# Moving the halves' sum and the weighing within VectorE's order of the late experts

## The chip, the cores and the metric

The kernel runs on one core of a Trainium2 chip. The metric is the device time of one execution in microseconds (us), the median of several. All times below are of that kind or come from one profiled execution.

## The reference

The reference is a model of two blocks on 256 tokens of width 1024, in fp32. The first block has an RG-LRU and convolution mixer and then PEER, the part that matters here. PEER scores 128 x 128 experts for each token and head, chooses 16 for each of 8 heads, and adds up their outputs:

```python
def block(args):
    tb, ib, gb = args
    ue = u_tab[ib]
    act = jax.nn.gelu(jnp.einsum("phkd,pd->phk", ue, tb))
    ve = v_tab[ib]
    return jnp.einsum("phk,phkd->pd", gb * act, ve)
```

The second block is a layer of differential attention with a feed-forward part and a layer of forgetting attention with one.

## The kernel before

The kernel computes PEER densely: the 16384 experts are 128 blocks of 128, and for every block j all 256 tokens are multiplied with the block's part of `u_tab`, put through GELU, weighed with a matrix of weights that is zero where a token did not choose the expert, and multiplied with the block's part of `v_tab`. Below, "expert j" is such a block. The weights of all blocks lie in `arena`. The last 60 blocks have their U product done in earlier stages; the first `LATE` = 68 have both products in the loop of late experts, the subject here.

To keep fp32 accuracy every weight piece (128 x 1024) is split in two: ScalarE copies `raw` to `high`, rounded to fp32r (`take_high`, line 677), and VectorE subtracts it from `raw` to give `low` (`take_low`, line 1367). The pieces pass through rings of `RING` = 4 slots in `raw`, `high` and `low`, in one order for the whole kernel (`Piece`). U and V pieces of the late experts alternate. SP loads a piece with one DMA of 512 KB once `slot_low` says that the low part of the piece four places earlier is done. `ahead(p)` splits the piece four places behind p; on ScalarE it first waits for `slot_done` of p, since TensorE must have finished with that slot. So `ahead(piece_v(j))` splits the V piece of expert j+2, and `ahead(piece_u(j + 3))` the U piece of expert j+5.

Each engine runs its own program in the order written; semaphores tie them. The four programs of step j of the late experts are, for j up to 65 (the U parts up to 64):

- TensorE: wait for `coef_low` of expert j; V product of expert j (`project_out`, 12 matmuls of 128x512, lines 1080 to 1084, into banks 0 to 3); wait for `u_summed` of expert j-1; U product of expert j+3 (`project_in_halves`, 8 pairs of matmuls, lines 1068 and 1070, into bank 4 + (j+3) % 4, which leaves two halves to be added).
- VectorE (before): `weigh(j + 2)` (line 1741, waits for `gelu_ready` of that expert), `ahead(piece_v(j))` (line 1367), `coef_low_part(j + 2)` (line 1377, waits for `coef_high`), `sum_halves(j + 3)` (line 1737, adds the two halves of the U product from the bank; waits for that product, and for `gelu_ready` of expert j+1, whose place in `u_sum` it takes), `ahead(piece_u(j + 3))` (line 1367).
- ScalarE: `gelu_block(j + 2)` (line 858, waits for `u_summed` of expert j+2 and for `coef_low` of expert j), `ahead(piece_v(j))` (line 677), `coef_high_part(j + 2)` (line 866, waits for `coef_ready`, which the weighing gives, and for the V product of expert j), `ahead(piece_u(j + 3))` (line 677).
- SP: the loads of V piece j and U piece j+3, places in the ring as above.

`expert_steps` runs step 0 unrolled, then 16 rounds of a hardware loop of four steps each, then step 65, then the steps of the early experts, which have no U product, sum, GELU or weighing. Ahead of step 0 VectorE runs a short opening: `sum_halves(0)`, `sum_halves(1)`, `weigh(0)`, `weigh(1)`, `coef_low_part(0)`, a piece, `coef_low_part(1)`, `sum_halves(2)`, two more pieces.

Of the kernel before, what the change touches and what calls it, by code (L numbers as in the profile page):

```python
# [72 lines left out]
LATE = NKEYS - EARLY  # L73
# [107 lines left out]
def piece_u(j, it=0):  # L181

    return Piece("expert", j if j < 3 else 2 * j - 2, it, 8)


def piece_v(j, it=0):

    return Piece("expert", 2 * j + 3, it, 8) if j < LATE - 3 else Piece("expert", j + LATE, it, 4)
# [16 lines left out]
def build(nc, x, w_mix, w_gate, w_out, w_query, keys, u_tab, v_tab, diff_qk, diff_v, diff_out,  # L205
# [3 lines left out]
    with ctx:  # L209
# [37 lines left out]
        def halves(b):  # L247

            return bank(b).rearrange("p (h t) -> p t h", h=2)
# [8 lines left out]
        def at(t, start, n):  # L258

            return t[:, bass.ds(start, n)]  # L260
# [1099 lines left out]
        def _(v):  # L1360
# [3 lines left out]
            def take_low(p, n=D):  # L1364

                v.wait_ge(slot_high[p.slot], p.count)
                v.tensor_tensor(cols(low, p, 0, n), cols(raw, p, 0, n), cols(high, p, 0, n).bitcast(F32), ALU.subtract  # L1367
                                ).then_inc(slot_low[p.slot], 1)

            def ahead(p, n=D):  # L1370

                if p.n + RING < TOTAL:
                    take_low(p.later(RING), n)
# [358 lines left out]
            def sum_halves(j, it=0, first=False):  # L1732
                p = piece_u(j, it)
                v.wait_ge(slot_done[p.slot], p.count)
                if not first:
                    v.wait_ge(gelu_ready, it * 4 + (j - 1))
                v.tensor_reduce(u_sum[j % 2], halves(4 + j % 4), AX.X, ALU.add).then_inc(u_summed, 1)

            def weigh(j, it=0):
                v.wait_ge(gelu_ready, it * 4 + (j + 1))  # L1740
                v.tensor_tensor(coef[j % 2], coef[j % 2], at(arena, it * 4 * SEQ + j * SEQ, SEQ), ALU.mult).then_inc(coef_ready, 1)

            def coef_low_part(j, it=0):
                v.wait_ge(coef_high, it * 4 + (j + 1))
                low_of(chunk_of(yl, j % 2), coefficients(j, it), chunk_of(yh, j % 2)).then_inc(coef_low, 1)

            def expert_step(j, it):
                if j + 2 < LATE:
                    weigh(j + 2, it)
                if j < LATE - 2:  # L1750
                    ahead(piece_v(j, it))
                if j + 2 < NKEYS:
                    coef_low_part(j + 2, it)
                if j + 3 < LATE:
                    sum_halves(j + 3, it)
                if LATE - 2 <= j < NKEYS - 1:
                    ahead(piece_v(j, it))
                if j + 3 < LATE:
                    ahead(piece_u(j + 3, it))
# [5 lines left out]
            coef_low_part(0)  # L1765
            ahead(piece_u(0))
            coef_low_part(1)
            sum_halves(2)
            for j in (1, 2):
                ahead(piece_u(j))  # L1770
            expert_steps(v, expert_step)

            last = piece_v(NKEYS - 1)
# [334 lines left out]
```

## Time and profile before

| | |
|---|---|
| median of 3 runs | 1773.5 us (1772.13 to 1775.72) |
| profiled execution | 1772.13 us, its span 1770.3 us |
| mean granted TensorE clock | 0.977 of 2.4 GHz |
| TensorE busy | 1681.9 us, 95% of the span |
| VectorE busy | 1309.1 us, 74% |
| ScalarE busy | 933.3 us, 53% |
| DMA | 292.38 MB, 165 GB/s over the span |

The busy time of TensorE is modelled from its instructions' starts, so a short wait can be hidden in it. Busy shares are averages over stages with different limits; the stretch of the late experts (from about 537 to 907 us of the span) is to be read by itself.

### The profile page before, as it was taken

The numbers are of one execution on the slowest core, as the hardware profiler recorded it, in microseconds if no ns is written. First come the engines' busy times: TensorE is split into PE (matmuls) and PEld (weight loads), VectorE is DVE, ScalarE is ACT, GpSimd is POOL, SyncE is SP. The second block draws the span as 40 slices with busy tenths as digits, with TensorE's granted clock in tenths as the row PEclk, the third lists the DMA queues.
The fourth block names the chain that finished last, engine by engine and source line by source line (L and its number), as shares of the span: only waits on it lengthen the run. The fifth ranks groups of instructions, "written<-read, shape, count | busy, mean of one in ns | idle before, by whom it ended". The sixth has DMA issues, their size and how long they took to land.

```text
span 1770.3 us, 28641 instructions
## 1 busy us (share of the span) xinstructions
PE 1681.9 (95%) x9910; PEld 1478.4 (84%) x9910; DVE 1309.1 (74%) x2461; ACT 933.3 (53%) x1618; POOL 107.9 (6%) x92
## 2 busy tenths in 40 slices
PE   7999899999999999999999998988999979889997
PEld 7999699989998888888888886866888868668886
DVE  6888779979997666666666666675777777567776
ACT  5666632268875444444445544554555545445554
POOL 0000000025550000000000000000000000000000
PEclk9999999999999999999999999998999989889999
DMA  5556633513335555555555565323555543245552
GB/s 203 176 173 213 222 117 126 203 54 110 118 117 208 187 188 189 187 186 188 188 189 190 193 227 182 112 104 121 195 183 190 189 145 128 93 150 189 183 194 99
DMA packets 83288, 292.38 MB, mean 165 GB/s; under 512 B 11153, under 2 KB 12945, under 8 KB 82833
## 3 DMA queue, kind: packets, MB, share of 16 engines
q1 hardware_dynamic: 81568, 286.00, 47.6%
q10 hardware_dynamic: 1648, 5.45, 0.9%
q8 instruction: 43, 0.70, 0.2%
q14 instruction: 29, 0.23, 0.0%
HBM read 289.31 MB, written 2.10 MB: 165 GB/s over the span
## 4 chain that ended last, share of the span: by engine, by line
PE 87%; issue 7%; DVE 3%; ACT 2%; POOL 0%; DMA 0%; SPq 0%; DVEq 0%; ACTq 0%; POOLq 0%
PE ps L1068 17%; PE ps L1080 10%; PE ps L1082 10%; PE ps L1084 10%; PE ps L1070 8%; PE ps L1051 7%; PE ps L1052 7%; PE ps L1053 7%; PE ps L1145 5%; PE ps L1169 3%; PE ps L1046 1%; ACT high L677 1%; DVE h_tok L1434 1%; DVE low L1367 1%; DVE x_parts L1388 0%
## 5 line engine op out<-in xcount | busy, mean ns | idle before, releaser
L1367 DVE TENSOR_TENSOR low<-raw,high 128x1024 fp32r<-128x1024 f32 (+1 forms) x517 | 621.9, 1210 | 254.6 <-ACT high L677 241.1
L677 ACT ACTIVATE high<-raw 128x1024 fp32r<-128x1024 f32 (+1 forms) x517 | 540.1, 1047 | 371.9 <-PE ps L1084 197.3
L1068 PE MATMUL ps<-x_parts,high 128*128 128x512 f32 x1248 | 446.3, 399 | 2.8 <-DVE x_parts L1377 2.8
L1070 PE MATMUL ps<-x_parts,low 128*128 128x256 f32 x1248 | 350.9, 281 | 0.0
L1051 PE MATMUL ps<-x_parts,low 128*128 128x256 f32 x1128 | 330.2, 293 | 10.6 <-DVE x_parts L1388 7.4
L1052 PE MATMUL ps<-x_parts,high 128*128 128x256 f32 x1128 | 321.4, 285 | 0.0
L1053 PE MATMUL ps<-x_parts,high 128*128 128x256 f32 x1128 | 321.3, 285 | 0.0
L1068 PEld LDWEIGHTS ps<-x_parts,high 128*128 128x128 f32 x1248 | 235.3, 189 | 60.5 <-DVE x_parts L1377 3.5
L1070 PEld LDWEIGHTS ps<-x_parts,low 128*128 128x128 f32 x1248 | 236.4, 189 | 4.1
L1051 PEld LDWEIGHTS ps<-x_parts,low 128*128 128x128 f32 x1128 | 218.9, 194 | 16.1 <-DVE x_parts L1388 8.0
L1052 PEld LDWEIGHTS ps<-x_parts,high 128*128 128x128 f32 x1128 | 219.0, 194 | 1.8 <-issue 1.7
L1053 PEld LDWEIGHTS ps<-x_parts,high 128*128 128x128 f32 x1128 | 218.5, 194 | 0.0
L1080 PE MATMUL ps<-high,yl 128*128 128x512 f32 x688 | 214.7, 393 | 0.4 <-DVE yl L1377 0.3
L1082 PE MATMUL ps<-low,yh 128*128 128x512 f32 x688 | 213.8, 392 | 0.0
L1084 PE MATMUL ps<-high,yh 128*128 128x512 f32 x688 | 212.1, 389 | 0.0
L1082 PEld LDWEIGHTS ps<-low,yh 128*128 128x128 f32 x688 | 129.1, 188 | 29.6
L1084 PEld LDWEIGHTS ps<-high,yh 128*128 128x128 f32 x688 | 129.1, 188 | 28.9
L1080 PEld LDWEIGHTS ps<-high,yl 128*128 128x128 f32 x688 | 121.4, 188 | 24.5 <-DVE yl L1377 1.2
L633 POOL TENSOR_SCALAR h_tok<-consts,yh,spare 128x128 f32<-128x128 f32 x64 | 89.4, 1404 | 218.3 <-ACT yh L813 158.6
L622 POOL TENSOR_TENSOR stats<-stats 128x1 f32<-128x1 f32 x14 | 12.4, 891 | 1319.4 <-DVE stats L1408 1319.4
L1145 PE MATMUL ps<-arena 128*128 128x256 f32 x384 | 83.5, 379 | 0.0
L1377 DVE TENSOR_TENSOR yl<-arena,yh 128x256 fp32r<-128x256 f32 x112 | 47.3, 422 | 47.4 <-ACT yh L866 39.3
(252 smaller groups left out, 1834.7 us busy)
## 6 DMA issues: line engine op xcount, KB each, us to landing
raw<-in_v_tab SPq DMA_DIRECT2D x128, 512.0 KB, 4.2
raw<-in_u_tab SPq DMA_DIRECT2D x104, 512.0 KB, 4.3
raw<-in_ffn_in SPq DMA_DIRECT2D x88, 512.0 KB, 4.1
raw<-in_w_mix SPq DMA_DIRECT2D x56, 512.0 KB, 4.3
raw<-in_ffn_out SPq DMA_DIRECT2D x44, 512.0 KB, 3.5
arena<-in_u_tab SPq DMA_DIRECT2D x24, 512.0 KB, 3.7
raw<-in_w_query SPq DMA_DIRECT2D x16, 512.0 KB, 5.7
raw<-in_diff_qk SPq DMA_DIRECT2D x16, 512.0 KB, 4.2
```

What stands on the lines that cost most here:

```text
L633: pool.tensor_scalar(one_hot_w[n % 2][:, 3 * PARTS:4 * PARTS], iota, sel_j[:, t:t + 1], weight[:, t:t + 1], ALU.is_equal, ALU.mult).then_i ...
L677: a.activation(cols(high, p, 0, n), cols(raw, p, 0, n), ACT.Copy).then_inc(slot_high[p.slot], 1)
L1051: pe.matmul(dst, left[1], right[0], start=start, stop=False)
L1052: pe.matmul(dst, left[0], right[1], start=False, stop=False)
L1053: return pe.matmul(dst, left[0], right[0], start=False, stop=stop)
L1068: pe.matmul(bank(b).rearrange("p (h t) -> p h t", h=2), cols(high, p, k * PARTS, PARTS), both[:, :, k, :], start=(k == 0), stop=False)
L1070: ins = pe.matmul(bank(b, 0, SEQ), cols(low, p, k * PARTS, PARTS), chunk_of(xh, k), start=False, stop=(k == KC - 1))
L1080: pe.matmul(bank(2 * t + half), src_low[:, xs], cols(high, p, half * HALF, HALF), start=first, stop=False)
L1082: pe.matmul(bank(2 * t + half), src_high[:, xs], cols(low, p, half * HALF, HALF), start=False, stop=False)
L1084: ins = pe.matmul(bank(2 * t + half), src_high[:, xs], cols(high, p, half * HALF, HALF), start=False, stop=last)
L1145: ins = pe.matmul(bank(4 + early % 4, 0, SEQ), early_u[early % 4][:, k * PARTS:(k + 1) * PARTS], chunk_of(xf, k), start=(k == 0), stop=(k ...
L1367: v.tensor_tensor(cols(low, p, 0, n), cols(raw, p, 0, n), cols(high, p, 0, n).bitcast(F32), ALU.subtract).then_inc(slot_low[p.slot], 1)
```

## The change

On VectorE the sum of the halves of expert j+2 is issued at the start of step j, in place of that of expert j+3 near the end of step j, and the weighing of expert j+2 is issued behind the low part of the V piece instead of ahead of it. The sum of expert 2 leaves the opening for step 0. The new order of a step on VectorE is: sum of j+2, low part of the V piece, weighing of j+2, low part of the coefficients of j+2, low part of the U piece. The other engines' programs are as before.

```diff
             def expert_step(j, it):
                 if j + 2 < LATE:
-                    weigh(j + 2, it)
+                    sum_halves(j + 2, it)
                 if j < LATE - 2:
                     ahead(piece_v(j, it))
+                if j + 2 < LATE:
+                    weigh(j + 2, it)
                 if j + 2 < NKEYS:
                     coef_low_part(j + 2, it)
-                if j + 3 < LATE:
-                    sum_halves(j + 3, it)
                 if LATE - 2 <= j < NKEYS - 1:
                     ahead(piece_v(j, it))
                 if j + 3 < LATE:
@@ -1765,7 +1765,6 @@
             coef_low_part(0)
             ahead(piece_u(0))
             coef_low_part(1)
-            sum_halves(2)
             for j in (1, 2):
                 ahead(piece_u(j))
             expert_steps(v, expert_step)
```

## Rows read from the trace of the kernel before

**Rows 1.** The page: the span, and the busy times.
```profile
span 1770.3 us, 28641 instructions
...
PE 1681.9 (95%) x9910; PEld 1478.4 (84%) x9910; DVE 1309.1 (74%) x2461; ACT 933.3 (53%) x1618; POOL 107.9 (6%) x92
```

**Rows 2.** Busy times of a stretch: PE, PEld, DVE, ACT, POOL, clock, DMA share, GB/s.
```profile
537.50:901.07 363.57, 363.57 (x1823) 305.53 (x1822) 249.52 (x328) 178.10 (x261) 0.00 (x0) 1.00 0.56 189
```

**Rows 3.** TensorE in order of time: start, duration, line, operation, count.
```profile
537.54 0.63 PE L1080 MATMUL ps<-high,yl 128*128 128x512 f32 x2
...
540.28 0.39 PE L1068 MATMUL ps<-x_parts,high 128*128 128x512 f32 x1
...
901.07 0.64 PE L1080 MATMUL ps<-high,yl 128*128 128x512 f32 x2
...
906.82 0.73 PE L1080 MATMUL ps<-high,yl 128*128 128x512 f32 x2
```

**Rows 4.** VectorE and ScalarE in order of time, one step and the end.
```profile
699.91 1.06 ACT L677 ACTIVATE high<-raw 128x1024 fp32r<-128x1024 f32 x1 [1.38 <-PE ps L1070]
...
701.00 1.23 DVE L1367 TENSOR_TENSOR low<-raw,high 128x1024 fp32r<-128x1024 f32 x1 [0.40 <-ACT high L677]
...
702.14 0.42 DVE L1741 TENSOR_TENSOR h_tok<-h_tok,arena 128x256 f32<-128x256 f32 x1
...
702.69 1.06 ACT L677 ACTIVATE high<-raw 128x1024 fp32r<-128x1024 f32 x1 [1.42 <-PE ps L1084]
703.65 0.40 ACT L866 ACTIVATE yh<-h_tok 128x256 fp32r<-128x256 f32 x1
703.78 1.23 DVE L1367 TENSOR_TENSOR low<-raw,high 128x1024 fp32r<-128x1024 f32 x1 [1.22 <-ACT high L677]
...
705.59 0.69 DVE L1737 TENSOR_REDUCE h_tok<-ps 128x256 f32<-128x512 f32 x1 [0.24 <-PE ps L1070]
...
906.34 0.42 DVE L1377 TENSOR_TENSOR yl<-h_tok,yh 128x256 fp32r<-128x256 f32 x1
```

**Rows 5.** VectorE and ScalarE in order of time in the opening.
```profile
532.40 0.68 DVE L1737 TENSOR_REDUCE h_tok<-ps 128x256 f32<-128x512 f32 x1
...
533.11 0.42 ACT L858 ACTIVATE h_tok<-h_tok 128x256 f32<-128x256 f32 x1 [2.52 <-DVE h_tok L1737]
533.44 1.04 ACT L677 ACTIVATE high<-raw 128x1024 fp32r<-128x1024 f32 x1
...
536.08 0.43 DVE L1741 TENSOR_TENSOR h_tok<-h_tok,arena 128x256 f32<-128x256 f32 x1 [0.15 <-ACT h_tok L858]
...
536.55 0.42 ACT L866 ACTIVATE yh<-h_tok 128x256 fp32r<-128x256 f32 x1 [0.17 <-DVE h_tok L1741]
...
536.87 1.99 ACT L677 ACTIVATE high<-raw 128x1024 fp32r<-128x1024 f32 x2
537.90 0.42 DVE L1377 TENSOR_TENSOR yl<-h_tok,yh 128x256 fp32r<-128x256 f32 x1
...
538.23 0.68 DVE L1737 TENSOR_REDUCE h_tok<-ps 128x256 f32<-128x512 f32 x1
538.83 2.35 DVE L1367 TENSOR_TENSOR low<-raw,high 128x1024 fp32r<-128x1024 f32 x2
```

**Rows 6.** Register work of two lines: duration in ns (min/median/max), starts.
```profile
L857 ACTq ALU_OP  x32: 35/35/35, 544.0 to 885.3; - x32
...
L1741 DVEq FUSED_REGOPS  x64: 57/57/75, 544.8 to 897.1; - x64
```

**Rows 7.** Busy times of two stretches, columns as in rows 2.
```profile
1125.00:1130.00 5.00, 3.94 (x32) 3.10 (x31) 4.90 (x12) 3.06 (x10) 0.00 (x0) 1.00 0.60 210
1420.00:1425.00 5.00, 2.35 (x11) 2.35 (x12) 3.91 (x5) 0.94 (x2) 1.73 (x2) 0.54 0.00 0
```

**Rows 8.** TensorE in order of time, with the idle time before each.
```profile
1127.01 0.93 PE L1238 MATMUL ps<-arena 64*128 64x128 f32 x8 [0.81 <-DVE arena L1856]
...
1422.65 3.67 PE L1046 MATMUL ps<-consts,h_tok 128*128 128x128 f32 x16 [6.35 <-DVE h_tok L1450]
```

## The prediction

> **What bounds the kernel now.** I read the page first [rows 1]: TensorE is busy for 95% of the span, so what counts is when its matmuls may start. The change touches only the late experts of the PEER stage, so next I took the busy times of that stretch [rows 2]: over 363.57 us, 65 steps, TensorE has no idle time and its granted clock is 1.00 (2.4 GHz), while VectorE is busy 249.52/65 = 3.84 us and ScalarE 178.10/65 = 2.74 us a step. Then the order of time on TensorE [rows 3]: the product with V of expert 0 starts at 537.54, that of expert 65 at 901.07, so a step takes 363.53/65 = 5.593 us. It is TensorE's own time: in the first step the V part takes 540.28 - 537.54 = 2.74 us and the U part the rest.
>
> The last view is VectorE and ScalarE in order of time over one step [rows 4]. The reader should look for which instruction waits for which. I write S for the sum of the halves, G for GELU, W for the weighing, CH and CL for high and low part of the coefficients, HV and LV for high and low part of the next V piece, HU and LU for those of the next U piece. In step j VectorE runs W(j+2), LV, CL(j+2), S(j+3), LU, ScalarE G(j+2), HV, CH(j+2), HU. In the rows S starts at 705.59 the moment that TensorE's U product is done, beside ScalarE's HU: it needs nothing of ScalarE's and lies off any chain between the two. ScalarE waits 1.42 us for TensorE ahead of HV, VectorE 1.22 us ahead of LV. Both engines have room and follow TensorE's pace.
>
> **The change, part by part.** No instruction is added or removed: 68 S, 68 W, as many DMAs and waits. Two things move on VectorE. S goes from the end of step j-1 (behind CL(j+1), ahead of LU) to the start of step j (behind LU). And W goes from ahead of LV to behind it. TensorE's, ScalarE's and SP's orders stay.
>
> Costed alone, the S move looks free: what it waits for (the U product of expert j+2) is done when LU of step j-1 has run. But G(j+2) on ScalarE waits for S(j+2), and G stands in ScalarE's order ahead of HV. So now:
> - LU, then S (VectorE's order), then G (waits for S), then HV (ScalarE's order), then LV (waits for HV), then W (VectorE's order, the second move), then CH (waits for W), then HU (ScalarE's order), then LU (waits for HU), and round again.
>
> Every link is a data wait or the order of an engine; eight instructions run one at a time, once per expert. Only CL(j+2) lies beside it, under HU. Before, this ring did not exist: S ran beside HU, and W beside HV.
>
> Its length, start to start:
> - HU to LU: 701.00 - 699.91 = 1.09 us; HV to LV: 703.78 - 702.69 = 1.09 us [rows 4]
> - LU to the next VectorE instruction: 702.14 - 701.00 = 1.14 us; the same for LV [rows 4]
> - S to G: 533.11 - 532.40 = 0.71 us; G to the high part behind it: 533.44 - 533.11 = 0.33 us [rows 5]
> - W to CH: 536.55 - 536.08 = 0.47 us; CH to the high part behind it: 536.87 - 536.55 = 0.32 us [rows 5]
>
> The last two lines come from the few microseconds ahead of the loop, where these four did run one behind the other; they are the only rows for these handoffs. The ring is 2 x 1.09 + 2 x 1.14 + 0.71 + 0.33 + 0.47 + 0.32 = 6.29 us. TensorE needs 5.593 us. The ring is 0.70 us longer, so it sets the pace.
>
> **From when on.** In the opening, S(2) at 538.23 goes, and the two low parts that stood at 538.83 follow CL(1) directly [rows 5]: the first at 538.23, the second at 539.37, S(2) at 540.51, G(2) 541.22, HV 541.55 (the V product of expert 0 is done by then), LV 542.64, W(2) 543.78, CH(2) 544.25, and CL(2) starts 0.45 later (0.42 for CH and 0.03 for the handoff, as between S and G) and ends at 545.12. TensorE wants it for the V product of expert 2 at 537.54 + 2 x 5.593 = 548.73: a lead of 3.61 us, which at 0.70 us a step is gone after five steps. From there on TensorE waits once a step for CL. The other waits are later in coming: the low U part of that step ends 1.09 + 1.22 us after HU starts at 544.57, that is 1.76 us after CL(2), while TensorE wants it 2.74 us after it starts on the V part. And HV and HU wait for products that finished a step earlier, with over 5 us to spare, so TensorE doesn't enter the ring and lengthen it.
>
> **The end of the stretch.** From CL(2) to CL(67) the ring goes round 65 times: 545.12 + 65 x 6.29 = 953.97. Before, CL(67) ended at 906.34 + 0.42 = 906.76, and the V product of expert 67 followed at 906.82 [rows 3, 4]. The difference is 47.2 us. Part of it is that experts 65 and 66 have no U product behind them: TensorE went through them in under 3 us each, and the ring takes 6.29 us for each. Behind expert 67 there is no S, G or W any more; the 60 steps that follow, like everything after them, do the same as before at their own pace, so nothing is given back. VectorE's idle time for TensorE ahead of S (0.24 us in the row) disappears, but it cost nothing. DMAs are issued as low parts are done, so they spread over a longer stretch; a raw buffer has two steps to be filled, as before.
>
> The sum: 1770.3 + 47.2 = 1817.5 us span. The profiled execution took 1772.1 us, 1.8 around its span, so 1819.3; the median of the runs, 1773.5, is 1.4 above that execution, so **1820.7 us**, 2.7% slower.
>
> **Bounds of what isn't shown.** In the loop the waits compare with registers. ScalarE's sequencer spends 35 ns on such a value, VectorE's 57 to 75 [rows 6]. If they are worked out while the engine is busy, nothing is added. If 75 ns is added at all four changes of engine, a ring takes 0.30 us more, 65 of them 19.5: 1840. From below: if handoffs took no time at all, the ring loses 4 x 0.03, 65 of them 7.8: 1813. I take nothing for the registers, since in the rows of the loop LV follows HV's end by 0.03 us [rows 4], with register waits in it.
>
> A changeover between engines costs 0.03 us here (532.40 + 0.68 to 533.11) [rows 5]. The Trainium skill (Advanced Engine Details and Errata, Network/Comms) has 50 to 100 ns for reading a semaphore from a sequencer; an estimate with that at four changeovers would make the ring 6.37 to 6.57 us and the time 1826 to 1839 us.
>
> **Rivals.**
> 1. *The ring is covered; nothing changes.* For it: VectorE works only 3.84 and ScalarE 2.74 us of 5.59, and low parts are made more than a step ahead of their use. Against it: no part of the ring can overlap another, and a lead of 3.6 us is used once. It decides if the ring is at most 5.59 us, 0.70 less than summed. Then TensorE keeps its pace: 1773.5. The gain would at most be the 0.2 us that expert 67 waited; a gain over 0.2% (3.5 us) has no source that I see.
> 2. *TensorE's clock falls.* It will idle 0.70 us in each step. Where it idled 0.81 us in one piece in the attention stage, the granted clock stayed 1.00, while the 5 us in which an idle time of 6.35 us ended had 0.54 [rows 7, 8]. If it did fall for every second step, these would take 11.19 us in place of 6.29 us, 30 of them adding 147 us: about 1968. The Trainium skill (TensorE: Matmul & The Clock Gate, A second HAM failure mode: psum-queue depth-cycling) tells of a kernel whose short idles between groups of matmuls made the clock go to and fro between its two levels; by that rule this rival would be the result. The rows speak against it.
> 3. *Only S matters, or only W.* With S moved alone, G still follows S behind LU, but W runs beside HV: the ring would be LU, S, G, HV, CH, HU: 1.14 + 0.71 + 0.33 + 0.96 (start of a high part to the next ScalarE instruction: 703.65 - 702.69) + 0.32 + 1.09 = 4.55 us, under 5.59 [rows 4, 5]. With W alone it would be G, HV, LV, W, CH, HU: 0.33 + 1.09 + 1.14 + 0.47 + 0.32 + 0.96 = 4.31 us. If LV for some reason does not hold W back, this is what remains, and no time changes: that is rival 1 by another road.
>
> **Chances.** The ring at about 6.29 us: 0.93, in itself 1813 to 1840. Rival 1, with its other road: 0.04. A gain: 0.01. Clock: 0.02. The range: 1811 to 1841 us. A difference under 0.2% can hardly be told from none for this kernel; faster 0.01, same 0.04, slower 0.95.
>
> **What would show it.** In the changed kernel's stretch of late experts: the start of S every 6.3 us, not 5.6; VectorE's idle times ahead of LV and LU, both "released by ScalarE's high part", and none for TensorE ahead of S; ScalarE's idle times no longer ended by TensorE but by S (ahead of G) and W (ahead of CH); TensorE idle 0.7 us a step, ended by CL, ahead of the V product, from expert 7 or so; granted clock 1.00; the first product with no U part behind it ending 47 us later; the rest of the kernel unchanged. It is wrong if S comes every 5.6 us, if TensorE waits for a low part rather than for CL, or if the granted clock drops in the stretch.

## The result, and the profile after

The changed kernel takes 1821.24 us (median of 4 runs, 1818.45 to 1823.67) against 1772.82 us for the kernel before in 4 runs beside it: ratio 1.0271, 95% interval 1.0248 to 1.0294. It is 2.7% slower; the forecast was 1820.7 us.

The page of the changed kernel, its answer to [rows 1]:

```profile
span 1819.9 us, 28641 instructions
...
PE 1699.5 (93%) x9910; PEld 1480.4 (81%) x9910; DVE 1309.7 (72%) x2461; ACT 933.1 (51%) x1618; POOL 107.6 (6%) x92
...
PE 64%; issue 16%; ACT 9%; DVE 8%; POOL 1%; DVEq 0%; ACTq 0%; DMA 0%; SPq 0%; POOLq 0%
```

The same line of the kernel before:

```profile
PE 87%; issue 7%; DVE 3%; ACT 2%; POOL 0%; DMA 0%; SPq 0%; DVEq 0%; ACTq 0%; POOLq 0%
```

Same instructions, same work. The last line of each is the chain of work that ended last, by engine ("issue" is time in it for which the profile shows no wait): TensorE's share falls from 87% to 64% of the span, and ScalarE and VectorE have come in. By shares of busy time nothing would have been seen: ScalarE has 51% and VectorE 72%, each two points less than before.

TensorE in order of time: the V products of experts 0, 6, 7, 8, 66, 67 and 68, each by its first pair of matmuls; the answer to [rows 3]:

```profile
537.79 0.63 PE L1080 MATMUL ps<-high,yl 128*128 128x512 f32 x2
...
571.31 0.64 PE L1080 MATMUL ps<-high,yl 128*128 128x512 f32 x2
...
576.92 0.72 PE L1080 MATMUL ps<-high,yl 128*128 128x512 f32 x2
...
583.25 0.72 PE L1080 MATMUL ps<-high,yl 128*128 128x512 f32 x2 [0.49 <-DVE yl L1377]
...
948.18 1.22 PE L1080 MATMUL ps<-high,yl 128*128 128x512 f32 x2 [3.29 <-DVE yl L1377]
...
954.35 0.72 PE L1080 MATMUL ps<-high,yl 128*128 128x512 f32 x2 [1.67 <-DVE yl L1377]
...
957.22 0.61 PE L1080 MATMUL ps<-high,yl 128*128 128x512 f32 x2
```

Up to expert 6 a step takes (571.31 - 537.79)/6 = 5.59 us as before. From expert 7 on it takes 6.33 us (576.92 to 583.25), in the mean up to expert 66 (948.18 - 576.92)/59 = 6.29 us, and what TensorE waits for is the coefficients' low part on VectorE. From expert 0 to expert 67 it takes 954.35 - 537.79 = 416.56 us, where before it was 906.82 - 537.54 = 369.28: **47.3 us more**. The two spans differ by 1819.9 - 1770.3 = 49.6 us. The rest is 0.25 us ahead of expert 0 and 2.1 us behind expert 67, where nothing was changed; the runs of one kernel lie further apart than that (1771.03 to 1775.72).

VectorE of the changed kernel in order of time, a little over one step; the answer to [rows 4]:

```profile
547.02 0.68 DVE L1737 TENSOR_REDUCE h_tok<-ps 128x256 f32<-128x512 f32 x1
549.22 1.23 DVE L1367 TENSOR_TENSOR low<-raw,high 128x1024 fp32r<-128x1024 f32 x1 [1.51 <-ACT high L677]
550.36 0.42 DVE L1741 TENSOR_TENSOR h_tok<-h_tok,arena 128x256 f32<-128x256 f32 x1
551.26 0.42 DVE L1377 TENSOR_TENSOR yl<-h_tok,yh 128x256 fp32r<-128x256 f32 x1 [0.48 <-ACT yh L866]
552.21 1.23 DVE L1367 TENSOR_TENSOR low<-raw,high 128x1024 fp32r<-128x1024 f32 x1 [0.52 <-ACT high L677]
553.35 0.69 DVE L1737 TENSOR_REDUCE h_tok<-ps 128x256 f32<-128x512 f32 x1
```

And ScalarE in the same step:

```profile
547.81 0.42 ACT L858 ACTIVATE h_tok<-h_tok 128x256 f32<-128x256 f32 x1 [1.97 <-DVE h_tok L1737]
548.14 1.04 ACT L677 ACTIVATE high<-raw 128x1024 fp32r<-128x1024 f32 x1
550.81 0.42 ACT L866 ACTIVATE yh<-h_tok 128x256 fp32r<-128x256 f32 x1 [1.63 <-DVE h_tok L1741]
551.13 1.04 ACT L677 ACTIVATE high<-raw 128x1024 fp32r<-128x1024 f32 x1
554.15 0.42 ACT L858 ACTIVATE h_tok<-h_tok 128x256 f32<-128x256 f32 x1 [1.97 <-DVE h_tok L1737]
```

Read by start times the two lists make one: S 547.02, G 547.81, HV 548.14, LV 549.22, W 550.36, CH 550.81, HU 551.13, LU 552.21, S 553.35. No ring instruction starts before the one ahead of it is done, but for the last 0.1 us or so of its recorded time where both are on one engine (LV's record ends at 549.22 + 1.23 = 550.45, W starts at 550.36). The idle times tell the same: ScalarE's end by VectorE twice a step, VectorE's by ScalarE; neither waits for TensorE any more.

### The profile page after: what moved, and what is told of

It reads as the page before. It is cut to its first block, busy times and chain, and to the rows that moved or that the text cites. A ratio compares the mean times of both kernels' runs of the same rounds, so it can differ in the third digit from the quotient of the medians.

```text
span 1819.9 us, 28641 instructions
## 1 busy us (share of the span) xinstructions
PE 1699.5 (93%) x9910; PEld 1480.4 (81%) x9910; DVE 1309.7 (72%) x2461; ACT 933.1 (51%) x1618; POOL 107.6 (6%) x92
## 3 DMA queue, kind: packets, MB, share of 16 engines
q1 hardware_dynamic: 81568, 286.00, 48.4%
## 4 chain that ended last, share of the span: by engine, by line
PE 64%; issue 16%; ACT 9%; DVE 8%; POOL 1%; DVEq 0%; ACTq 0%; DMA 0%; SPq 0%; POOLq 0%
PE ps L1068 9%; ACT high L677 8%; PE ps L1051 7%; PE ps L1052 7%; PE ps L1053 7%; PE ps L1080 7%; PE ps L1082 7%; PE ps L1084 7%; PE ps L1070 5%; PE ps L1145 5%; PE ps L1169 3%; DVE h_tok L1737 3%; DVE h_tok L1741 2%; DVE low L1367 1%; PE ps L1046 1%
## 5 line engine op out<-in xcount | busy, mean ns | idle before, releaser
L1080 PE MATMUL ps<-high,yl 128*128 128x512 f32 x688 | 220.6, 402 | 32.3 <-DVE yl L1377 32.3
L858 ACT ACTIVATE h_tok<-h_tok 128x256 f32<-128x256 f32 x68 | 28.4, 418 | 131.6 <-DVE h_tok L1737 131.6
L866 ACT ACTIVATE yh<-h_tok 128x256 fp32r<-128x256 f32 x68 | 28.4, 418 | 107.6 <-DVE h_tok L1741 107.6
```

The source lines that it names most:

```text
L1080: pe.matmul(bank(2 * t + half), src_low[:, xs], cols(high, p, half * HALF, HALF), start=first, stop=False)
```

## The experiments

The theory to be tested is the closed ring of eight instructions; the rivals are that each move costs for itself, in proportion to the steps that have it, or that VectorE's time in a step or its new order costs whatever the other engine does. Seven kernels, each timed with the kernel before on the same chip.

### Only the sum's move

```diff
                 if j + 2 < LATE:
                     sum_halves(j + 2, it)
+                if j + 2 < LATE:
+                    weigh(j + 2, it)
                 if j < LATE - 2:
                     ahead(piece_v(j, it))
-                if j + 2 < LATE:
-                    weigh(j + 2, it)
```

(The edit is against the changed kernel.)

> Only the sum of the halves is moved to the start of the step; the weighing stays ahead of the low part of the V piece. Ring theory: the closed chain is broken at the weighing and would be LU, S, G, HV, LV, CL, LU = 1.14 + 0.71 + 0.33 + 1.09 + 1.14 + 0.34 = 4.75 us, under TensorE's 5.59 us, so no change: ratio to the kernel before 1.000, within 0.002. Rival (each move costs for itself, the sum's as well as the weighing's, and the two add up to 47 us): clearly slower, some 10 to 40 us; if the sum's late place is the whole cause, 1.027.

Measured: 1774.14 us against 1773.25, ratio 1.0006 (0.9996 to 1.0015): no change. VectorE in a step of it:

```profile
701.02 1.23 DVE L1367 TENSOR_TENSOR low<-raw,high 128x1024 fp32r<-128x1024 f32 x1 [0.71 <-ACT high L677]
702.16 0.69 DVE L1737 TENSOR_REDUCE h_tok<-ps 128x256 f32<-128x512 f32 x1
703.53 0.43 DVE L1741 TENSOR_TENSOR h_tok<-h_tok,arena 128x256 f32<-128x256 f32 x1 [0.69 <-ACT h_tok L858]
704.36 1.23 DVE L1367 TENSOR_TENSOR low<-raw,high 128x1024 fp32r<-128x1024 f32 x1 [0.40 <-ACT high L677]
705.50 0.42 DVE L1377 TENSOR_TENSOR yl<-h_tok,yh 128x256 fp32r<-128x256 f32 x1
706.67 1.22 DVE L1367 TENSOR_TENSOR low<-raw,high 128x1024 fp32r<-128x1024 f32 x1 [0.75 <-ACT high L677]
```

The late sum does what was said of it: GELU must wait for it, and W for GELU (the idle time of 0.69 us ahead of W). From LU at 701.02 to CL at 705.50 it takes 4.48 us, with 0.34 more 4.82 (4.75 were expected), and then the chain stands still until TensorE gives a slot free. ScalarE's high U part shows that:

```profile
705.58 1.06 ACT L677 ACTIVATE high<-raw 128x1024 fp32r<-128x1024 f32 x1 [0.94 <-PE ps L1070]
```

### Only the weighing's move

```diff
-                if j + 2 < LATE:
-                    weigh(j + 2, it)
                 if j < LATE - 2:
                     ahead(piece_v(j, it))
+                if j + 2 < LATE:
+                    weigh(j + 2, it)
```

(Against the kernel before; the sums stay where they were.)

> Only the weighing is moved behind the low part of the V piece; the sum of the halves of expert j+3 stays near the end of step j and in the opening. Ring theory: G, HV, LV, W, CH, HU, G = 4.31 us, under 5.59 us, no change: ratio 1.000, within 0.002. Rival (each move costs for itself): the rest of the 47 us that the sum's move alone does not show; if the weighing's late place is the whole cause, 1.027.

Measured: 1772.8 us against 1773.25, ratio 1.0004 (0.9993 to 1.0014): no change. So the parts cost nothing each, and 2.7% together. That a part does harm for itself is refuted, for both, to within the intervals (at most 1.0015, some 3 us).

### The changed kernel, with one swap on ScalarE

VectorE keeps the changed kernel's order. On ScalarE:

```diff
-                if j + 2 < LATE:
-                    gelu_block(j + 2, it)
                 if j < LATE - 2:
                     ahead(piece_v(j, it))
+                if j + 2 < LATE:
+                    gelu_block(j + 2, it)
                 if j + 2 < NKEYS:
                     coef_high_part(j + 2, it)
```

> The changed kernel with one more edit, on ScalarE: the high part of the V piece is issued ahead of GELU in each step. VectorE's order stays that of the changed kernel. Ring theory: GELU no longer stands between the sum and the high part, the chain LU, S, LV, W, CH, HU, LU is 1.14 + 0.60 + 1.14 + 0.47 + 0.32 + 1.09 = 4.76 us, under 5.59: back to the kernel before, ratio 1.000 within 0.002. Rival (VectorE's new order costs whatever ScalarE does): 1.027 as for the changed kernel.

Measured: 1775.59 us against 1773.25, ratio 1.0014 (1.0004 to 1.0024). Of the 47 us all but some 2 are gone, with VectorE's order untouched; it is the tie between the engines' orders that costs. The interval lies above 1, so some 2 us seem to be left. In the trace TensorE comes to expert 67 with a wait:

```profile
905.03 0.73 PE L1080 MATMUL ps<-high,yl 128*128 128x512 f32 x2 [0.99 <-DVE yl L1377]
```

With expert 0's V product starting at 534.84, from expert 0 to 67 it takes 370.19 us, 0.9 more than before. The other microsecond or so of the median I can't place; the profiled execution's span is 1769.1 us, under that of the kernel before. The kernel with the weighing's move alone has the same 0.9 us and a ratio of 1.0004, so the 0.9 us doesn't settle it; the cause of these 2 us stays open.

### The weighing back ahead in one step of four

Against the changed kernel:

```diff
                 if j + 2 < LATE:
                     sum_halves(j + 2, it)
+                early = j == 4
+                if early and j + 2 < LATE:
+                    weigh(j + 2, it)
                 if j < LATE - 2:
                     ahead(piece_v(j, it))
-                if j + 2 < LATE:
+                if not early and j + 2 < LATE:
                     weigh(j + 2, it)
```

> The changed kernel, but in one of four steps (j = 4 of each round of the loop, 16 steps in all) the weighing is back ahead of the low part of the V piece. Ring theory: 49 rounds of 6.29 us and 16 of 4.75 us in place of 65 of 6.29, 24.6 us less than the changed kernel; TensorE's lead of 3.6 us is spent once. So 22 to 24 us slower than before, ratio 1.013. Rival (each changed step costs its share, 47.6 us over 66 steps, whatever its neighbours do): 50 of 66 steps, +36 us, ratio 1.020.

Measured: 1798.81 us against 1773.25, ratio 1.0138 (1.0121 to 1.0155). The starts of S show long and short rounds:

```profile
700.87 0.68 DVE L1737 TENSOR_REDUCE h_tok<-ps 128x256 f32<-128x512 f32 x1
...
707.12 0.68 DVE L1737 TENSOR_REDUCE h_tok<-ps 128x256 f32<-128x512 f32 x1
...
711.84 0.68 DVE L1737 TENSOR_REDUCE h_tok<-ps 128x256 f32<-128x512 f32 x1
```

6.25 us for a round with the full ring, 4.72 us for one without. From expert 0 to 67 it takes 929.33 - 537.05 = 392.28 us, 23.0 more than before (22 to 24 expected; 36 by shares). The medians differ by 25.6 us, a little more than expected. One reason shows in the trace, in the V products of experts 66, 67 and 68:

```profile
923.77 0.73 PE L1080 MATMUL ps<-high,yl 128*128 128x512 f32 x2 [2.42 <-DVE yl L1377]
...
929.33 0.73 PE L1080 MATMUL ps<-high,yl 128*128 128x512 f32 x2 [2.56 <-DVE yl L1377]
...
933.78 0.62 PE L1080 MATMUL ps<-high,yl 128*128 128x512 f32 x2
```

After the waits of 2.42 and 2.56 us the granted clock is 0.63 from 929.3 to 932 us and 0.76 from 932 to 935 us. Expert 67's V product takes 933.78 - 929.33 = 4.45 us here, where it took 909.68 - 906.82 = 2.86 us before: 1.6 us more, with nothing left to hide them.

### The weighing back ahead in two steps of four

The same edit with `early = j in (2, 4)`.

> The changed kernel, but in two of four steps (j = 2 and 4) the weighing is back ahead of the low part of the V piece. Ring theory: 33 rounds of 6.29 us and 32 of 4.75 us are 359.6 us, 5.53 us a step in the mean, just under TensorE's 5.59, and TensorE's lead of 3.6 us covers the long steps: 0 to 1 us slower than before, ratio 1.000 within 0.002. Rival (each changed step costs its share): 34 of 66 steps, +25 us, ratio 1.014.

Measured: 1774.45 us against 1773.38, ratio 1.0007 (0.9998 to 1.0017): no change. The starts of S:

```profile
702.71 0.68 DVE L1737 TENSOR_REDUCE h_tok<-ps 128x256 f32<-128x512 f32 x1
...
709.03 0.68 DVE L1737 TENSOR_REDUCE h_tok<-ps 128x256 f32<-128x512 f32 x1
...
713.89 0.68 DVE L1737 TENSOR_REDUCE h_tok<-ps 128x256 f32<-128x512 f32 x1
```

A long round of 6.32 us and a short one of 4.86. Half the rounds still have the ring's length, and they cost nothing: the four rounds from 697.77 to 720.14 us take 22.37 us, 5.59 us each, TensorE's pace. From expert 0 to 67 it is 370.61 us, 1.3 more than before, for which the wait of 1.42 us ahead of expert 67 stands. This is the point of the whole case: what counts is the mean length of the rounds against TensorE's 5.59 us, with the pieces made ahead covering the swings.

### Each low part in four subtractions

In both kernels, for the late experts only, in place of the one subtraction of 128x1024 (`expert_step` calls this for both pieces where it called `ahead`):

```diff
+            def ahead_in_quarters(p):
+                p = p.later(RING)
+                v.wait_ge(slot_high[p.slot], p.count)
+                for c in range(4):
+                    ins = v.tensor_tensor(cols(low, p, c * SEQ, SEQ), cols(raw, p, c * SEQ, SEQ),
+                                          cols(high, p, c * SEQ, SEQ).bitcast(F32), ALU.subtract)
+                ins.then_inc(slot_low[p.slot], 1)
```

In the kernel before:

> The kernel before with each low part of the late experts' loop written as four subtractions of 128x256 in place of one of 128x1024. An instruction of that size starts 0.33 to 0.34 us after the one ahead of it, so four take about 1.36 us where one took 1.14: 0.44 us more VectorE time a step. Ring theory: the low parts lie beside TensorE's work here, no closed chain is longer than 5.59 us, no change: ratio 1.000 within 0.002. Rival (VectorE's time in a step counts by itself): about +29 us, 1.016.

Measured: 1773.8 us against 1773.38, ratio 1.0004 (0.9994 to 1.0014). VectorE is busier (271.34 us of the stretch 537.5 to 901 us, where the kernel before has 249.45), and nothing comes of it.

In the changed kernel:

> The changed kernel with each low part of the late experts' loop written as four subtractions of 128x256. Ring theory: both low parts lie in the ring, so every round is 2 x 0.22 = 0.44 us longer, 6.73 us, and 65 rounds add 28.6 us to the changed kernel: some 76 us over the kernel before, ratio 1.043. Rival (a fixed cost of the new order, not a chain's length): as the changed kernel, 1.027.

Measured: 1848.05 us against 1773.38, ratio 1.0418 (1.0401 to 1.0436). VectorE of it:

```profile
703.40 1.43 DVE L1380 TENSOR_TENSOR low<-raw,high 128x256 fp32r<-128x256 f32 x4 [1.43 <-ACT high L677]
704.75 0.41 DVE L1750 TENSOR_TENSOR h_tok<-h_tok,arena 128x256 f32<-128x256 f32 x1
705.64 0.42 DVE L1386 TENSOR_TENSOR yl<-h_tok,yh 128x256 fp32r<-128x256 f32 x1 [0.48 <-ACT yh L866]
706.59 1.43 DVE L1380 TENSOR_TENSOR low<-raw,high 128x256 fp32r<-128x256 f32 x4 [0.52 <-ACT high L677]
707.94 0.68 DVE L1746 TENSOR_REDUCE h_tok<-ps 128x256 f32<-128x512 f32 x1
```

Four take 1.35 us from start to the next instruction, where one took 1.14: 0.21 more, twice a round. From the first sum in the loop to the last, 65 rounds, it takes 975.89 - 540.50 = 435.39 us, where the changed kernel takes 408.95: 26.4 us more, 0.41 a round. The same VectorE time that costs nothing outside the ring is paid in full inside it. The spans differ by 1847.3 - 1819.9 = 27.4 us; behind the ring, expert 67's V product takes 985.18 - 980.73 = 4.45 us in place of 2.87, with the granted clock at 0.67 from 980 to 985 us, after waits of 3.73 and 1.98 us ahead of experts 66 and 67. The 1.0418 lies a little under the 1.043 forecast, as the rounds grew by 0.41 us and not by 0.44.

## Why the prediction was right

**The time.** Forecast 1820.7 us, measured 1821.24. That it fits within 0.5 us is partly luck: the medians differ by 48.4 us, not 47.2, the kernel before came out at 1772.82 and not at the 1773.5 that the sum started from, and single runs of one kernel lie up to 5 us apart. What the forecast is to be compared with is the stretch of the late experts, below.

**The pace of TensorE before.** Right, 5.59 us; the changed kernel keeps it as long as the lead lasts.

**The ring.** Right: the eight instructions stand in the trace in the order given. Its length was forecast as 6.29 us. The first sum within it starts at 540.76, the last (expert 67's) at 949.71: 408.95/65 = 6.29 us. The links weren't each right, though. S to G is 0.79 us in the first round shown, where 0.71 was taken; HV to LV is 1.08, W to CH 0.45, not 1.09 and 0.47; and rounds differ:

```profile
553.35 0.69 DVE L1737 TENSOR_REDUCE h_tok<-ps 128x256 f32<-128x512 f32 x1
...
559.68 0.68 DVE L1737 TENSOR_REDUCE h_tok<-ps 128x256 f32<-128x512 f32 x1
...
565.94 0.68 DVE L1737 TENSOR_REDUCE h_tok<-ps 128x256 f32<-128x512 f32 x1
```

6.33 us, then 6.26.

**Nothing for the registers.** This step missed, by little. I took the register work as hidden, because LV follows HV within 0.03 us in the loop [rows 4]. But there a single wait is behind it. GELU has two waits that compare with registers, and in the chain of waits of the changed kernel the second one's value is worked out only once the first is met:

```profile
603.70 0.69 DVE h_tok L1737
604.41 0.04 ACTq L857
604.45 0.04 issue
604.49 0.04 ACT h_tok L858
```

That is 0.08 us more between S and G than in the opening. It shows in two rounds of the loop's four (S to G 0.79 or 0.80, else 0.72; in the next round L857's register work is done at 607.73, long before the sum starts at 610.02), that is 0.04 us a round, 2.6 us over 65. That the other links came out shorter by as much is luck. The upper bound, 0.30 us a round, was far too careful. The 50 to 100 ns that the Trainium skill (Advanced Engine Details and Errata, Network/Comms) has for reading a semaphore from a sequencer would have made the ring 6.37 to 6.57 us by the forecast's estimate. The measured mean of 6.29 is below that: a changeover takes 0.03 us here, and 0.11 with a register's value in it.

**From when on, and what waits.** Right: the lead holds up to expert 6, and the first late V product is that of expert 7 (576.92, with a first pair 0.72 us long in place of 0.64); the wait is for CL. Its size in the row is 0.49 us, though the step is 0.74 us longer: the ends of matmuls are modelled, and the first pair after a wait is shown longer too. So such a wait is to be read from start to start.

**The end of the stretch.** Right: forecast 47.2 us for experts 0 to 67, measured 47.3, experts 65 and 66 among them; the 60 steps behind them are at their former pace, and nothing is given back.

**The rivals.** The ring isn't covered (rival 1). Either move alone is free, as rival 3 had it, but LV does hold W back. For S moved alone rival 3 gave a ring of 4.55 us; it left out the longer way round, through LV and CL, which the trace has at 4.82 us. Both are under 5.59, so nothing hung on it. The clock (rival 2): the granted clock of the stretch is 1.00, as before, with some sixty short waits of TensorE in it. The psum-queue depth-cycling that the Trainium skill (TensorE: Matmul & The Clock Gate, A second HAM failure mode) tells of did not come about. The granted clock did fall once, at the longest wait, ahead of expert 66:

```profile
940.00:945.00 5.00, 4.48 (x21) 3.16 (x19) 3.15 (x5) 2.18 (x4) 0.00 (x0) 1.00 0.45 133
945.00:948.00 3.00, 0.00 (x0) 0.00 (x0) 1.94 (x3) 1.37 (x3) 0.00 (x0) 0.99 0.47 160
948.00:951.00 3.00, 2.82 (x7) 2.24 (x8) 1.87 (x3) 1.11 (x3) 0.00 (x0) 0.50 0.58 176
951.00:954.00 3.00, 1.67 (x7) 1.00 (x5) 1.70 (x3) 1.37 (x3) 0.00 (x0) 0.94 0.49 167
```

These are busy times, with columns as in [rows 2]. After 3.29 us without a matmul the clock is 0.50 (1.2 GHz) for some 3 us. It cost nothing: TensorE then still waited 1.67 us for expert 67. The prediction had named a fall of the clock in the stretch as a sign of being wrong. It had seen that experts 65 and 66 would be done in under 3 us and then wait for the ring, but not what a wait of that length does to the clock; in two of the other kernels such a fall came at the very end of the ring and cost 1.6 us.

## What to carry to other kernels

Two engines with idle time in every step (VectorE 39% of the changed kernel's stretch, ScalarE 56%) can still set the pace, if their orders and their waits on each other close a ring. Before moving an instruction in an engine's order, follow the waits and the orders of all engines round once and add up start-to-start times; compare the mean over the loop's steps with the step of the bounding engine. Time added to VectorE cost nothing outside the ring (1.0004) and all of itself inside it, and two moves that were each free closed the ring together.

## What the runs showed of the hardware

- A handoff between ScalarE and VectorE takes about 0.03 us from the end of the one instruction to the start of the other, and 0.08 us more where a second wait's value has yet to be worked out in a register.
- The granted clock fell to 0.50 after one wait of 3.29 us (changed kernel), and was as low as 0.63 after two waits of 2.42 and 2.56 us with one V product between them (one early weighing in four). It stayed 1.00 through waits of some 0.5 us once a step (changed kernel), through those of 0.9 us once a step (changed kernel with quarters), and through a single one of 1.42 us (two early weighings in four).
- A subtraction of 128x1024 written as four of 128x256 takes 1.35 us in place of 1.14 us, start to next start.
